# Top-k key selection: rounds of maximum and replace in place of a bitwise threshold search

### Which function is being tuned?

```python
raw = jnp.einsum('bthi,bsi->bths', qi, ki_all)
iscore = jnp.einsum('bth,bths->bts', wi, jax.nn.relu(raw))
admissible = kcid[None, :] <= qcid[:, None]
iscore = jnp.where(admissible[None], iscore, -jnp.inf)
_, sel = lax.top_k(iscore, n_sel)          # n_sel: 256 prompt, 36 sample
...
logits = jnp.einsum('btkgd,btnkd->btkgn', q, k_sel) * DH_C ** -0.5
p = jax.nn.softmax(logits, axis=-1)
o = jnp.einsum('btkgn,btnkd->btkgd', p, v_sel)
```

### What does the change do?

The bit search, its ties and the constant `bits` are removed. A tile's keys are now selected by rounds: `max` finds the eight largest scores of each row, `match_replace` overwrites them with a marker, and after 32 rounds (5 for the sample tile) the marked places are the chosen keys. Tiles 1 to 3 are selected directly after their own scores, ahead of the scores of the next tile, and 4, 6 and 8 token projections are put there into TensorE's order. Tiles 4 to 6 and the sample tile are selected after all scores. The 32 rounds of tile 7 are moved into the attention phase, where they are spread over the pairs of tiles 0 to 6 in proportion to their key counts.

```diff
@@ -257,6 +257,7 @@
 NK = [META + P * (t + 1) for t in range(NT)] + [SK]
 KEY_AT = [sum(NK[:t]) for t in range(TT + 1)]
 LATE = (NT - 2, NT - 1)
+LEFT = [NT - 1] * (TOPK_P // 8)
 EXTRA = 4
 
 SCORE_AT = [sum(NK[s] for s in range(t) if (s in LATE) == (t in LATE)) for t in range(TT)] + [
@@ -316,11 +317,7 @@
         acc, part = both("acc", [P, ALL]), both("part", [P, PROMPT // 2 + P])
         al = Bump(m, "p2_", m.END - TT * 1024, m.END)
         m.late_score = al("late_score", [P, sum(NK[t] for t in LATE)])
-        late_spare = al("late_spare", [P, NK[1]])
-        bfm, top, one = cols(m, "bfm"), al("top", [P, 8]), al("one", [P, 1])
-        chosen = [t for t in range(NT) if NK[t] > TOPK_P]
-        cnt, need = al("cnt", [P, len(chosen)]), al("need", [P, len(chosen)])
-        best, trial, step = (al(n, [P, len(chosen)], I32) for n in ("best", "trial", "step"))
+        bfm, top = cols(m, "bfm"), al("top", [P, 8])
         al = Bump(m, "p2_", m.own_o, m.HTO)
         qiz, kiC = al("qiz", [P, NSEQ, P]), al("kiC", [P, NSEQ, P])
         ps = [ctx.enter_context(nc.psum_tensor(f"p2_{i}", [P, 512], F32)) for i in range(6)]
@@ -337,7 +334,7 @@
         others = [(t, g) for t in range(TT + 1) for g in range(2)]
         order = []
         for t in range(TT):
-            fill = 0
+            fill = {1: 4, 2: 6, 3: 8}.get(t, 0)
             order += [("tokens", t, 2), ("scores", t, 0)] + [("tokens", *x) for x in others[:fill]]
             others = others[fill:]
         order += [("tokens", MT, 2)] + [("tokens", *x) for x in others]
@@ -578,58 +575,42 @@
                         new = score_of(m, score, NT, P, SK)
                         own.link(nc.vector.tensor_tensor(new, new, cols(m, "otherseq"), ALU.add))
 
-                def count(limit, i, t, op=ALU.is_ge):
-                    at = KEY_AT[t]
-                    return nc.vector.tensor_scalar(m.bias[:, at:at + NK[t]], score_of(m, score, t, 0, NK[t]), limit, 0.0, op, ALU.add,
-                                                   accum_out=cnt[:, i:i + 1])
-
-                def bit_search():
-                    for i, t in enumerate(chosen):
-                        ins = count(0.0, i, t)
-                    own.link(ins)
-                    own.link(nc.vector.tensor_scalar(best[:, :], cnt[:, :], float(TOPK_P), -1.0, ALU.is_lt, ALU.mult))
-                    for b in range(31):
-                        bit = cols(m, "bits")[:, b:b + 1].bitcast(I32)
-                        own.link(nc.vector.tensor_tensor(trial[:, :], best[:, :], over(bit, [P, len(chosen)]), ALU.bitwise_xor))
-                        for i, t in enumerate(chosen):
-                            ins = count(trial[:, i:i + 1].bitcast(F32), i, t)
-                        own.link(ins)
-                        own.link(nc.vector.tensor_scalar(step[:, :], cnt[:, :], float(TOPK_P), float(1 << (30 - b)), ALU.is_ge, ALU.mult))
-                        own.link(nc.vector.tensor_tensor(best[:, :], best[:, :], step[:, :], ALU.bitwise_xor))
-
-                def place_of(t):
-                    return late_spare[:, 0:NK[t]] if t == 1 else score[:, 0:NK[t]]
-
-                def first_ties():
-                    limit = lambda i: best[:, i:i + 1].bitcast(F32)
-                    for i, t in enumerate(chosen):
-                        ins = count(limit(i), i, t, ALU.is_gt)
-                    own.link(ins)
-                    own.link(nc.vector.tensor_scalar(need[:, :], cnt[:, :], -1.0, float(TOPK_P), ALU.mult, ALU.add))
-                    for i, t in enumerate(chosen):
-                        at, N = KEY_AT[t], NK[t]
-                        tie, x, tmp = m.bias[:, at:at + N], score_of(m, score, t, 0, N), place_of(t)
-                        own.link(nc.vector.tensor_scalar(tie, x, limit(i), None, ALU.is_equal))
-                        own.link(nc.vector.tensor_tensor_scan(tmp, over(one[:, 0:1], [P, N]), tie, 0.0, ALU.mult, ALU.add))
-                        own.link(nc.vector.scalar_tensor_tensor(tmp, tmp, need[:, i:i + 1], tie, ALU.is_le, ALU.mult))
-                        own.link(nc.vector.scalar_tensor_tensor(tmp, x, limit(i), tmp, ALU.is_gt, ALU.add))
-                        own.link(nc.vector.tensor_scalar(tie, tmp, 0.0, NEG, ALU.is_equal, ALU.mult))
-                        own.link(nc.vector.memset(m.bias[0:64, at + N - 64:at + N], NEG))
-
-                def sample_keys():
-                    src = score_of(m, score, NT, 0, SK + EXTRA)
-                    for k in range((TOPK_S + EXTRA) // 8):
-                        own.link(nc.vector.max(top[:, :], src))
-                        own.link(nc.vector.match_replace(src, top[:, :], src, TAKEN))
-                    key_bias(nc, own, m, NT, src[:, 0:SK])
-
-                for t in range(TT):
+                def top_keys(t):
+                    N, n = NK[t], (TOPK_P if t < NT else TOPK_S + EXTRA) // 8
+                    n -= LEFT.count(t)
+                    if n == 0:
+                        return
+                    if N <= TOPK_P and t < NT:
+                        key_bias(nc, own, m, t, None)
+                        return
+                    src = score_of(m, score, t, 0, N if t < NT else N + EXTRA)
+
+                    def a_round(k):
+                        nc.vector.max(top[:, :], src).then_inc(round_own, 1)
+                        dve.wait_ge(round_own, 2 * k + 1)
+                        nc.vector.match_replace(src, top[:, :], src, TAKEN).then_inc(round_own, 1)
+                        dve.wait_ge(round_own, 2 * k + 2)
+                    if n > 8:
+                        assert n % 8 == 0
+
+                        with dve.Fori(0, n // 8) as r:
+                            for k in range(8):
+                                a_round(k)
+                            nc.vector.sem_clear(round_own)
+                    else:
+                        for k in range(n):
+                            a_round(k)
+                        nc.vector.sem_clear(round_own)
+                    if t not in LEFT:
+                        key_bias(nc, own, m, t, src[:, 0:N])
+
+                for t in range(4):
                     scores(t)
-                own.link(nc.vector.memset(one[:, :], 1.0))
-                key_bias(nc, own, m, 0, None)
-                bit_search()
-                sample_keys()
-                first_ties()
+                    top_keys(t)
+                for t in range(4, TT):
+                    scores(t)
+                for t in range(4, TT):
+                    top_keys(t)
 
 
 def phase_recurrent(nc, m, d):
@@ -1347,9 +1328,22 @@
                     dve.wait_ge(o_moved, p + 1)
                     nc.vector.tensor_tensor(m.tm[:, t, c:c + P], pO[p % 2][:, 0:P], m.tm[:, t, c:c + P], ALU.mult).then_inc(o_used, 1)
 
-                n_masked = 0
+                def late_rounds(done):
+                    nonlocal n_round
+                    while n_round < len(LEFT) and n_round * sum(weight) < len(LEFT) * done:
+                        late = LEFT[n_round]
+                        src = score_of(m, None, late, 0, NK[late])
+                        own.link(nc.vector.max(top[:, :], src))
+                        own.link(nc.vector.match_replace(src, top[:, :], src, TAKEN))
+                        n_round += 1
+                        if late not in LEFT[n_round:]:
+                            key_bias(nc, own, m, late, src)
+
+                n_masked = n_round = 0
+                weight = [NK[tile_of(p)] for p in range(NP) if tile_of(p) < LATE[1]]
                 for p in range(NP):
                     t, ks = tile_of(p), key_spans(tile_of(p))
+                    late_rounds(sum(weight[:p + 1]))
                     if p >= 2:
                         dve.wait_ge(turned, groups_to[2 * p - 2])
 
```

More of the change, by code:

```diff
@@ L67 @@
                   ("seqmask", NSEQ), ("otherseq", P), ("tri", P), ("headmask", HA),
-                  ("iota16", NE), ("bits", 31), ("unit_rows", TOK // UNIT), ("rowid", TT), ("slotid", UNITS), ("bfm", FM)):
+                  ("iota16", NE), ("unit_rows", TOK // UNIT), ("rowid", TT), ("slotid", UNITS), ("bfm", FM)):
     CONSTS[_name] = (_at, _at + _n)
@@ L2266, in constants @@
         "otherseq": np.where(p // SLEN == c(P) // SLEN, 0.0, NEG), "tri": p < c(P), "headmask": p // DKA == c(HA),
-        "iota16": c(NE) + 0 * p, "bits": (np.int32(1) << np.arange(30, -1, -1, dtype=np.int32)).view(np.float32)[None, :] + np.zeros((P, 1), np.float32),
-        "unit_rows": np.where(c(TOK // UNIT) > 0, UNIT * c(TOK // UNIT), -1) + 0 * p, "rowid": p + P * c(TT), "slotid": c(UNITS) + 0 * p, "bfm": np.zeros((P, FM)),
+        "iota16": c(NE) + 0 * p, "unit_rows": np.where(c(TOK // UNIT) > 0, UNIT * c(TOK // UNIT), -1) + 0 * p, "rowid": p + P * c(TT), "slotid": c(UNITS) + 0 * p, "bfm": np.zeros((P, FM)),
     }
```

### Where does the old version spend its time?

The page is one execution under the profiler, slowest core; times in us unless marked ns, Lnnn a source line. Parts: engine busy times, 40 slices in busy tenths (PEclk is TensorE's granted clock), DMA queues, the critical chain, the costliest instruction groups (busy, mean ns, idle before and its releaser), DMA issues. The chain is left out here.

```text
span 1383.3 us, 18207 instructions
## 1 busy us (share of the span) xinstructions
PE 1201.9 (87%) x5971; PEld 663.8 (48%) x5972; DVE 681.0 (49%) x1861; ACT 447.5 (32%) x845; POOL 419.6 (30%) x469
## 2 busy tenths in 40 slices
PE   4899999999998268896978899999839999999990
PEld 3455655455554146684655584555533333333330
DVE  7115699999992055524645522222561322222227
ACT  6224100211111322203666531111315444444417
POOL 0001021106388522105876005442111333333210
PEclk9999899999999557766999999999759999999995
DMA  9300000011010200004000004532714798968445
GB/s 369 144 16 1 1 1 1 0 31 31 31 45 0 65 0 1 1 3 153 1 1 2 1 1 175 193 135 95 273 31 143 208 280 292 330 208 273 87 132 204
DMA packets 35774, 136.92 MB, mean 99 GB/s; under 512 B 9658, under 2 KB 12266, under 8 KB 30842
## 3 DMA queue, kind: packets, MB, share of 16 engines
q1 hardware_dynamic: 28218, 108.79, 21.2%
q0 software_dynamic: 7488, 27.27, 8.4%
HBM read 101.24 MB, written 34.80 MB: 98 GB/s over the span
## 5 line engine op out<-in xcount | busy, mean ns | idle before, releaser
L439 PE MATMUL p<-hT,p_wfm 128*128 128x512 f32 (+1 forms) x624 | 207.4, 495 | 2.1 <-PEq L106 2.1
L2166 PE MATMUL p_G<-p_wgu,p_xT 128*64 x416 | 186.2, 601 | 0.4 <-ACT p_xT L2091 0.4
L2168 PE MATMUL p_G<-p_high_gu,p_xT 128*64 128x512 f32 x416 | 186.2, 601 | 0.0
L453 PE MATMUL p<-p_wtm,hT 128*128 128x399 f32 (+1 forms) x480 | 165.6, 504 | 0.0
L439 PEld LDWEIGHTS p<-hT,p_wfm 128*128 128x128 f32 x624 | 105.7, 192 | 104.1 <-issue 104.1
L453 PEld LDWEIGHTS p<-p_wtm,hT 128*128 128x128 f32 (+1 forms) x480 | 85.6, 180 | 77.4 <-issue 14.6
L1987 POOL DMA_INDIRECT sum_rows<-p_ys,p_dest_of x26 | 55.4, 2131 | 199.1 <-DVE p_ys L2028 199.1
L2101 ACT COPY p_high_gu<-p_wgu 128x1024 f32 x104 | 101.0, 1042 | 39.8 <-issue 36.8
L583 DVE TENSOR_SCALAR_CACHE_REDUCE key_bias<-p_score,p_trial 128x272 bf16<-128x272 f32 (+4 forms) x155 | 108.4, 759 | 1.1
L1367 DVE CUSTOM_DVE_ANT_0 p_logit<-p_L,key_bias 128x272 f32<-128x272 f32 (+6 forms) x120 | 56.9, 500 | 105.2 <-PE p_L L1435 81.0
L2166 PEld LDWEIGHTS p_G<-p_wgu,p_xT 128*64 128x64 f32 x416 | 55.3, 138 | 110.5 <-issue 110.5
(11 more groups left out here) (454 smaller groups left out, 2075.3 us busy)
## 6 DMA issues: line engine op xcount, KB each, us to landing
p_wgu<-in_w_gu SPq DMA_DIRECT2D x16, 2048.0 KB, 9.4
p_wd<-in_w_down SPq DMA_DIRECT2D x16, 1024.0 KB, 12.3
p_wfm<-in_w_fm SPq DMA_DIRECT2D x13, 512.0 KB, 3.7
p_wtm<-in_w_tm SPq DMA_DIRECT2D x8, 598.5 KB, 15.7
p_x<-in_x SPq DMA_DIRECT2D x9, 512.0 KB, 9.4
h_rows<-p_x SPq DMA_DIRECT2D x9, 512.0 KB, 14.8
p_h<-h_rows SPq DMA_DIRECT2D x9, 512.0 KB, 3.3
h_rows<-p_h SPq DMA_DIRECT2D x9, 512.0 KB, 2.7
```

Of the source, the lines that this page charges most:

```text
L439: mm = nc.tensor.matmul(ps[3 * u + c][:, 0:b - a], w[:, u, k, :], m.hT[:, k, a:b], start=k == 0, stop=k == KD - 1)
L453: mm = nc.tensor.matmul(bank["tokens", n][0:rows, 0:TG], stream, m.wtm[:, k, g * TG:(g + 1) * TG], start=k == 0, stop=k == KD - 1)
L2166: nc.tensor.matmul(pG[u][low, :], xT[:, u, k, low], wgu[:, ds(slot, 1), k, :].rearrange("p a n -> p (a n)"), start=k == 0, stop=k == KD - 1)
L2168: mm = nc.tensor.matmul(pG[u][high, :], xT[:, u, k, high], high_gu[:, u, k, :], start=k == 0, stop=k == KD - 1)
```

### How long did it take before?

| what | value |
|---|---|
| time, median of 3 runs | 1386.63 us (1385.14 to 1390.08) |
| the profiled execution's own time, its span | 1385.14 us, 1383.3 us |
| TensorE busy | 1201.9 us (87%) |
| VectorE busy | 681.0 us (49%) |
| ScalarE busy | 447.5 us (32%) |
| GpSimd busy | 419.6 us (30%) |
| TensorE busy from 100 to 400 us | 300 of 300 us |
| TensorE busy from 445 to 475 us | 6.1 of 30 us |
| VectorE busy from 200 to 400 us | 195.0 of 200 us |
| VectorE busy from 430 to 460 us | 0 of 30 us |
| counting passes of the bit search, 7 tiles x 31 bits | 182.1 us |
| attention phase, first to last logit mask on VectorE | 635.8 to 828.1 us |

### What happened to the run time?

Change in run time: +3.9%.

The changed kernel takes 1441.53 us (median of 4 runs, 1434.11 to 1445.07) against 1385.89 us of the kernel before (4 runs, 1382.95 to 1390.08): ratio 1.0392, 95% interval 1.0343 to 1.0442. It is 56 us slower. The profiled execution took 1444.74 us, with a span of 1442.0 us.

The account below looks back on a forecast made before the run. The prediction took VectorE's rounds to end the projection phase 22 us later and to exceed its attention waits by 30 us: 1387 + 22 + 30, about 1437 us, 8 in 10 between 1405 and 1460 us.

Parts of the forecast that it names:

- The price of a round: VectorE's rounds: 0.99 us over 260 scores, each pass growing 1.04 ns an element; 32 rounds take 32 us (tile 1) to 84 us (tile 7).
- The borrowed slope: Each of a round's two passes on VectorE grows 1.04 ns an element, as the counting pass does between 272 and 1040 elements.
- The order of work in the projection phase: Rounds for tiles 1 to 3 hold scores 4 until about 233 us; filler projections run out some 20 us early; scores end near 274 us.
- What the projection phase had ended with: Before the change, the projection phase ends with GpSimd's last convolution and key scaling at 463 us, 40 us after VectorE's last operation.
- The attention phase: 84 us of rounds enter 28 head pairs and exceed VectorE's waits by 0.4 to 1.9 us a pair, about 30 us in all.
- the attention term: The 30 us added to the forecast sum for rounds exceeding VectorE's waits for logits in the attention phase.
- the projection term: The 22 us added to the forecast sum: VectorE's rounds end the projection phase near 485 us, behind the present end.
- The way to a faster end: Whole kernel: cheaper rounds, hidden VectorE, shorter third convolution and rounds fitting the attention waits give 1380 us; faster had chance 0.06.
- cheaper rounds: Part of the 1380 us case: VectorE's rounds cost less than assumed; no separate size given.
- a VectorE that stays hidden behind the other engines: Part of the 1380 us case: VectorE stays hidden behind TensorE and GpSimd; no separate size given.
- a shorter third convolution on GpSimd: Part of the 1380 us case: GpSimd's third convolution, 33 us beside the tie-breaking and 24 us alone, gets shorter.
- rounds that fit into the waits of the attention phase: Part of the 1380 us case: the attention rounds fit into VectorE's waits, 3.3 us in a 7.1 us pair of tile 6.

### Why was the prediction right, and where it was off?

The kernel became 56 us slower (1441.53 against 1385.89 us), and 1437 us had been forecast. The main cause is VectorE's work: a selection by rounds takes 64 passes over a tile's scores for 256 keys, where the bit search took 32 counting passes and six for the ties, and over 1040 scores a pass of a round takes 1.23 us, a counting pass 1.29 us. Selection held VectorE for 266 us before (157 to 423 us); the rounds take 343 us of the projection phase when they stand by themselves (157 to 500 us, with all scores taken first) and 84 us of the attention phase (32 times 2.61 us). The rounds come to the time in two places. Without tile 7's rounds in the attention phase the kernel took 1408.5 us, 33 us less; with half the rounds of tiles 1 to 6 in the projection phase it took 1421.4 us, 20 us less. (These two kernels leave out part of the selection; they took 1.013 and 1.024 times the kernel before on their chip, the changed kernel 1.039 times.)

- **The price of a round** (one maximum and one replace over a tile's scores) was taken from five rounds over 260 scores, 0.99 us each, and a growth of 1.04 ns an element and pass, borrowed from the counting pass of the bit search. That gave 2.34 us for 912 scores; the trace has 2.35 us. The borrowed slope was right, and with it VectorE's end in the projection phase: 485 us forecast, 485.6 us measured. One piece of that sum was not listed: 274 us, 200 us for three tiles and 5 us for the sample tile make 479 us; the rest stands for loop ends and key biases, some 7 us of the 212.4 us measured for this part.
- **The order of work in the projection phase** was forecast to end the scores at 274 us, with TensorE short of work for some 20 us. The scores ended at 273.1 us; TensorE stood 14.8 us. GpSimd's first convolution, which waits for TensorE, began 19.9 us later than with half the rounds (337.9 against 318.1 us); the other 5 us are, by estimate, the lower clock around the stops (16 projection products took 8.1 us right behind the second one, 5.6 us elsewhere). With all scores taken first, TensorE no longer stood for VectorE, but VectorE ended at 500.0 us and the kernel took 1455.9 us: the sum of the rounds binds. In the changed kernel this is close, as the output stores, held up by TensorE's stops, would have ended the phase only 1.3 us earlier; these stops too are the rounds' doing, and with half the rounds they are gone.
- **What the projection phase had ended with** was named wrongly, and this step of the forecast failed. It put the end at 463 us, at GpSimd's key scaling, and counted 22 us from there. The output stores ended it: the last was issued at 466.35 us and the next phase began at 469.3 us, 2.9 us behind that issue, as also in the kernel with half the rounds. The phase therefore became 17.4 us longer, not 22.
- **The attention phase** was forecast to lose 30 us, as the excess of each pair's rounds over VectorE's wait for logits. From the first to the last mask the rounds cost 31.2 us (228.4 us with, 197.2 us without), and the one ahead of the first mask 1.8 us. The mechanism held as well: with every second round left out the phase took 202.8 us, so 16 rounds, at most one to a pair of heads, cost 5.6 us and the other 16 cost 25.6 us more.
- **Not in the forecast: TensorE's clock.** In the profiled executions the recurrent phase (between the projection phase and the attention phase) was 5.2 us longer, and the attention phase without any round 4.9 us longer, in two tiles where the granted clock was lower (tile 1: 0.67 against 0.95). The recurrent phase, up to TensorE's first logit product, took from 154.3 to 170.8 us in the six kernels profiled, at mean clocks from 0.71 to 0.61; the shortest was in the kernel with half the rounds in the projection phase, and 161.4 us were taken by the one without tile 7's rounds, with the same code up to there as the changed kernel. Whether the change moves this time on average is left open. The sum came out close in part by luck, because errors cancel: these 10 us were missing in it and the attention term was 3 us too small, while the projection term was 4.6 us too large.
- **The way to a faster end** that the forecast named (1380 us) rested on four steps: cheaper rounds, a VectorE that stays hidden behind the other engines, a shorter third convolution on GpSimd, and rounds that fit into the waits of the attention phase. One was sound: GpSimd's third convolution took 33.6 us beside the tie-breaking (397.7 to 431.4 us) and 24.1 us beside the rounds (417.4 to 441.5 us). It was worth nothing in the changed kernel, as TensorE and VectorE were later by more; where TensorE did not stand for VectorE, the last store came 2.9 us (all scores first) and 3.6 us (half the rounds) earlier than before. The Trainium skill, page "SBUF — State Buffer", section "Who interferes with whom", says that a VectorE instruction with two inputs from SBUF gets in the way of a GpSimd instruction that reads SBUF, and that one with a single input and outside of the modes that use both ports does not. The traces agree: the tie-breaking has operations with two such inputs, both passes of a round read one tile of scores, and the convolution took 33.6 and 24.1 us beside them. In the kernel before, the first convolution took 24.2 us beside the counting passes, and a product over 519 columns in the third took 2.94 us during the tie-breaking, 1.59 us in the fourth, when VectorE was idle; which operations of the tie-breaking held GpSimd up was not separated. The other three steps failed: rounds were not cheaper than assumed (2.35 us for 912 scores), VectorE ended the projection phase, and the waits of the attention phase did not hold the rounds.

The phases add up, in the two profiled spans: 17.4 us in the projection phase, 6.9 us up to the first mask (5.2 and 1.8 us, rounded), 36.1 us from there to the last mask and 1.7 us less behind it make 58.7 us, from 1383.3 to 1442.0 us.

### What carries over to other kernels?

Count the passes over the data before the operations saved: selecting k of N by maximum and replace costs k/4 passes over the scores, a search by bits 32 and six for the ties here, so that at 256 keys the rounds took 64 passes against 38, while five rounds for the sample rows took 5 us. Work that is spread into an engine's waits is free only as far as it fits into the wait of each step: 16 rounds of 2.6 us cost 5.6 us in all, the next 16 cost 25.6 us. An engine with 46 us of slack at the end of a phase is no reserve if the change moves its end by more than that (62 us here), and what ends a phase is read from the first issue behind it, not from the last busy engine.

### What was not expected of the hardware?

The recurrent phase, the same instructions in all kernels, took from 154.3 us (mean granted clock 0.71) to 170.8 us (0.62) in the profiled executions, up to TensorE's first logit product. A loop end between groups of eight rounds left VectorE idle for 0.40 to 0.55 us before the next MAX8, 7.7 us in 18 times. TensorE's two stops of 6.8 and 8.0 us in the projection phase cost more than their length: its granted clock was 0.51 from 170 to 180 us and 0.50 from 230 to 240 us.
